# A float32 three-layer transformer block on one core: the low parts of the second layer's queries and keys are written by GpSimd instead of VectorE

## Chip, cores and metric

One core of a Trainium2 chip runs the whole program in one launch. The metric is the device time of one execution in microseconds (us), lower is better; the kernel before has a median of 2296.82 us over three runs.

## What is computed

The input is a sequence of 512 tokens of width 1024. Three layers follow one another, each with a mixing part and a feed-forward part (width 2816, with a convolution over three tokens): layer 0 mixes by a block attention and a top-k attention, layer 1 by the dilated attention below, and the third ("block 2") by a window attention, a global attention and a gated recurrence, merged by gates. The change is in layer 1 (the second causal layer), of which this is the part that matters:

```python
h = rmsnorm(x, attn_norm[1])
qc, kc, vc = split_cols(h @ w_in_odd[0], [1024, 1024, 1024])   # 16 heads of 64
for window, dilation in ((128, 1), (512, 4), (2048, 16)):
    logits = q @ k.T * 64 ** -0.5 + bias_of_distance           # only keys of this pattern
    o, lse = softmax(logits) @ v, logsumexp(logits)
mixed = sum over the patterns of softmax(lse) * o
x = x + mixed @ w_o[1]
```

The kernel computes the three patterns as one attention: a table of the bias by distance holds the logarithm of how many patterns contain a distance.

## The kernel before, in words

**Split numbers.** TensorE multiplies in a reduced form of float32. Where precision matters, a float32 matrix is held as two, a high part (the value rounded by a copy to float32r) and a low part (the value less its high part), and a product is three matmuls: high by high, low by high, high by low (lines 487 to 489). A weight tile is loaded by the sync queue (SP) into `raw`, ScalarE copies its high part to `wH` (`ac_high`, line 469), VectorE subtracts to get its low part `wL` (`ve_low`, line 474), and SP reloads `raw` once the low part is there.

**Lanes.** Each engine has a program of its own (`tensor_program`, `vector_program`, ...), and engines meet only at semaphores. A `Signal` gives each step a count; a wait for a step is a wait for its count. Inside a layer's attention, two streams of work are laid side by side: the *fill* (`pe_fill`, `ac_fill`, `ve_fill`, `sp_fill`: units of 128 output columns of a projection, 8 ticks each, a tick being three matmuls of 512 columns) and the *steps* (`pe_pairs`, `ac_pairs`, `ve_pairs`: 32 steps, a pair of heads and a block of 128 queries each). `follow` walks both by a fixed order (`layer_order`): in layer 1 84 ticks first, then per step half of the step, ticks, the other half, ticks. The order of each engine's instructions is therefore fixed by hand.

**Layer 1's queries and keys.** There are eight pairs of heads, p = 0 to 7; below, "pair p" means the two heads 2p and 2p + 1. For each, two units make the query (q) and the key (k), 128 rows (two heads of 64) by 512 tokens:

1. TensorE ends the unit's 24 matmuls in a PSUM bank.
2. VectorE multiplies by the token's norm factor and writes the full value to `qk` (lines 1001 and 1004, signal `qk_s`).
3. ScalarE copies the high part to `qr` or `kHr` (line 930, in `ac_fill`, at tick 1 of the next unit; signal `qk_h`).
4. VectorE subtracts the high part from the full one and writes the low part to `qr` or `kLr` (line 976, in `ve_fill`, at tick 3 of the next unit; signal `ev_v`). This is what the change moves.
5. TensorE computes the scores of a pair at its steps 4p to 4p + 3, in two groups, by three small matmuls per head and block (line 1433): query low by key high, query high by key high, query high by key low in some order. It waits for both low parts ahead of the first matmul of a group.

Further, per step: VectorE adds the bias from `tm` and takes the row minimum (line 1517, scores are negated), ScalarE takes the exponential with its sum (line 1479), VectorE takes the reciprocal and scales (lines 1525, 1532), TensorE turns the probabilities (line 1465), ScalarE copies them to `PT` (line 1491), and once per pair TensorE multiplies them by the values (line 1450), ScalarE and VectorE write the result's two parts (`mixH`, `mixL`, lines 1484, 1507). The pair order of blocks is 3, 1, 2, 0, so the steps' rows are 512, 256, 384 and 128 wide.

The full values `qk` have one buffer for queries and one for keys; VectorE waits, before it writes the next pair's, until the low part of the last has been made. `kHr` and `kLr` have two buffers each, the queries three.

**GpSimd** works in the feed-forward parts (lines 2017 and 2019: product and low part of the hidden activations) and in the sums of squares (line 536). It also waits in order: in `pool_program` the sums of squares for `ffn1` follow directly on layer 0's feed-forward.

Where `ev_v` is waited for by TensorE in `pe_pairs`:

```python
pe.wait_ge(*ev_v.at(qkv(a.layer, "q", p).n))
pe.wait_ge(*ev_v.at(qkv(a.layer, "k", p).n))
```

Of the kernel before, what the change touches and what calls it, by code (L numbers as in the profile page):

```python
# [8 lines left out]
F = mybir.dt.float32  # L9
R = mybir.dt.float32r  # L10
U8 = mybir.dt.uint8
ALU = mybir.AluOpType
# [137 lines left out]
def build_in(nc, t, out, ctx):  # L150
    signals = []

    def signal(name):
        signals.append(Signal(ctx.enter_context(nc.semaphore(name))))
        return signals[-1]
# [219 lines left out]
    def M(name, a=0, b=None):  # L375
# [26 lines left out]
    at_b = signal("at_b")  # L402
    at_s, at_bz, at_i, at_m, at_x, at_r, at_p, at_t, at_c, at_pv, at_fh, at_low = (
        signal("at_" + x) for x in ("s", "bz", "i", "m", "x", "r", "p", "t", "c", "pv", "fh", "low"))
    ah_p = signal("ah_p")
    up_s, rt_mm, rt_c = signal("up_s"), signal("rt_mm"), signal("rt_c")
    cv_a, cv_v, sg_a, sg_p, gh_s, gl_s = (signal(x) for x in ("cv_a", "cv_v", "sg_a", "sg_p", "gh_s", "gl_s"))
    sg2, sgv = signal("sg2"), signal("sgv")
# [353 lines left out]
    SPLIT = (1,)  # L762
# [20 lines left out]
    def is_split(x):  # L783
        return x.kind in ("q", "k") and x.layer in SPLIT
# [184 lines left out]
    def ve_fill(ve, layer):  # L969
        for x in fill[layer]:  # L970
            for i in range(x.ticks):
                if i == 3 and x.u and is_split(fill[layer][x.u - 1]):
                    y_ = fill[layer][x.u - 1]
                    full, high, low = split_of(y_)
                    ve.wait_ge(*qk_h.at(y_.n))
                    ve.do.tensor_tensor(low, full, high.bitcast(F), ALU.subtract).then_inc(*ev_v.up(y_.n))
                if i == x.ticks // 2 and x.u:
                    ve_low(ve, fill[layer][x.u - 1].n + 3)
                if i < x.ticks - 1:
                    yield  # L980
            if x.kind == "qi":
                for u in range(2):
                    r_, other = slice(64 * u, 64 * u + 64), slice(64 - 64 * u, 128 - 64 * u)
                    ve.wait_ge(*ev_a.at((x.n, u)))
                    ve.do.tensor_tensor(turned(qiS[x.c][other, u, :]), in_blocks(x.bank[r_, late]),
                                        turned(qiS[x.c][r_, u, :].bitcast(F)), ALU.subtract).then_inc(*ev_v.up((x.n, u) if u == 0 else x.n))
                if x.c == 1:
                    ve_index_factors(ve)
                elif x.c == 2:
                    ve_factor(ve, 0)  # L990
                elif x.c == 4:
                    ve_index_key(ve)
            elif x.kind in ("q", "k"):
                ve.wait_ge(*gemm.at(x.n))
                ve.wait_ge(*rs_s.at(f"attn{layer}"))
                if is_split(x):
                    if x.c:
                        ve.wait_ge(*ev_v.at(qkv(layer, x.kind, x.c - 1).n))
                    f_ = qk_full[x.kind == "k"]
                    if x.kind == "q":  # L1000
                        ve.do.scalar_tensor_tensor(turned(f_[:]), in_blocks(x.bank), -0.125, in_blocks(rs[:]),
                                                   ALU.mult, ALU.mult).then_inc(*qk_s.up(x.n))
                    else:
                        ve.do.tensor_tensor(f_[:], x.bank, rs[:], ALU.mult).then_inc(*qk_s.up(x.n))
                    yield
                    continue
                if x.c >= 3:
                    ve.wait_ge(*at_s.at((attn[layer].key, 4 * (x.c - 3) + 3)))
                if x.kind == "q":
                    ve.do.scalar_tensor_tensor(turned(qT[:, x.c % 3, :]), in_blocks(x.bank), -0.125, in_blocks(rs[:]),  # L1010
                                               ALU.mult, ALU.mult).then_inc(*ev_v.up(x.n))
                else:
                    ve.do.tensor_tensor(kT[:, x.c % 3, :], x.bank, rs[:], ALU.mult).then_inc(*ev_v.up(x.n))
            elif x.kind == "V" and x.u == 2:
                ve_factor(ve, 1)
            elif x.kind == "wo":
                if x.half and x.c:
                    ve_gain(ve, f"ffn{layer}", x.c - 1)
                ve_add(ve, (x.name, x.half), x.c, x.bank, x.n)
                if x.half and x.c == 7:  # L1020
                    ve_gain(ve, f"ffn{layer}", 7)
            if x.u == len(fill[layer]) - 1:
                ve_low(ve, x.n + 3)
            yield
# [386 lines left out]
    def pe_pairs(pe, a):  # L1411
        for s in range(35):
            if s < 32 and s % 4 < 2:
                p = s // 4
                these = (s, s + 1) if s % 4 == 0 else (s + 1, s + 2)
                if s == 0 and a.layer == 0:

                    pe.wait_ge(*sc_rl.at(23))
                elif s == 0:
                    values_ready(pe, 1, 7)  # L1420
                if s:
                    pe.wait_ge(*at_m.at((a.key, s - 1, 1)))
                if s and s % 4 == 0:

                    pe.wait_ge(*at_c.at((a.key, s - 2)))
                pe.wait_ge(*ev_v.at(qkv(a.layer, "q", p).n))
                pe.wait_ge(*ev_v.at(qkv(a.layer, "k", p).n))
                for q in these:
                    i = a.block_of(q)
                    for n_, (low, high) in enumerate(((0, kHr), (1, kHr), (0, kLr)) if a.layer in SPLIT else ()):  # L1430
                        for u in range(2):
                            r0 = 64 * u
                            ins = pe.do.matmul(a.score_at(q, u), q_half(p, low)[i][r0:r0 + 64, :],
                                               high[r0:r0 + 64, p % 2, :128 * (i + 1)], start=n_ == 0, stop=n_ == 2)
                    for u in range(0 if a.layer in SPLIT else 2):
                        r0 = 64 * u
                        ins = pe.do.matmul(a.score_at(q, u), qT[r0:r0 + 64, p % 3, i * 128:i * 128 + 128],
                                           kT[r0:r0 + 64, p % 3, :128 * (i + 1)], start=True, stop=True)
                    if q == s:
                        ins.then_inc(*at_s.up((a.key, q)))  # L1440
                ins.then_inc(*at_s.up((a.key, these[1])))
            if (p := a.end_of(s - 2)) is not None:
                if p >= 1:
                    pe.wait_ge(*at_low.at((a.key, p - 1)))
                values_ready(pe, a.layer, p)
                pe.wait_ge(*at_c.at((a.key, s - 2)))
                for b in range(4):
                    for u in range(2):
                        c0 = 64 * u
                        ins = pe.do.matmul(bank[7][c0:c0 + 64, 128 * b:], value_rows(a.layer, p, b)[:, c0:c0 + 64],  # L1450
                                           PT[:, u, b, 128 * b:], start=b == 0, stop=b == 3)
                ins.then_inc(*at_pv.up((a.key, p)))
            yield
            if 1 <= s <= 32:
                q = s - 1
                for u in range(2):
                    pe.wait_ge(*(ah_p if u in shared(a, q) else at_p).at((a.key, q, u)))
                if q:
                    pe.wait_ge(*at_c.at((a.key, q - 1)))
                if q % 4 == 0:  # L1460

                    pe.wait_ge(*at_m.at((a.key, q + 1, 1)))
                for u in range(2):
                    for b in range(a.block_of(q) + 1):
                        ins = pe.do.transpose(a.turns_of(q)[:, u, b, :], Pr[:, q % 2, u, b * 128:b * 128 + 128], ident)
                ins.then_inc(*at_t.up((a.key, q)))
            yield
# [101 lines left out]
    def ve_toeplitz(ve, a):  # L1569
        def bias(h, i, s, u):  # L1570
            if is_masked(a, s):
                ve.wait_ge(*at_bz.at((a.key, s, u)))
                return sq[u][:, :128 * (i + 1)]
            ve.wait_ge(*d_tm[h % 4].at((a.key, h)))
            return tm[h % 4][:, 384 - 128 * i:512]
        return bias

    def po_masked(po, a):
        steps = [s for s in range(32) if is_masked(a, s)]
# [1634 lines left out]
    def pool_program(po):  # L3214
        po.do.memset(ssum[:], 0.0).then_inc(*warm_s.up(0))
        po_masked(po, E0)
        for m in range(8):
            po_squares(po, "ffn0", m)
        po_ffn(po, 0)
        for m in range(8):  # L3220
            po_squares(po, "ffn1", m)
        po_ffn(po, 1)
        po_block2(po)
        po_recurrence(po)
        po_merge(po)
        po_ffn(po, 2)
        po_half_square(po, "final", 6, 1)
# [181 lines left out]
```

## Time and profile before

| what | value |
|---|---|
| median of 3 runs | 2296.82 us (2296.67 to 2296.83) |
| the profiled execution | 2296.94 us |
| its span (first to last instruction) | 2294.9 us |
| TensorE (PE) busy | 2282.8 us, 99% |
| VectorE (DVE) busy | 1430.7 us, 62% |
| ScalarE (ACT) busy | 1100.1 us, 48% |
| GpSimd (POOL) busy | 373.2 us, 16% |
| layer 1's score steps | about 728 to 862 us of the span |

The profile lists each instruction with its start and duration. In a list of instructions in order of time, the columns are: start in us from the beginning of the span, duration in us (of a merged row, the whole), engine, line of the kernel, operation, output and inputs, count, and in brackets the idle time of the engine before it with what released it. Matmuls are pipelined: one of 512 columns is shown 0.39 us long, but the next starts 0.23 us after it, so that "busy" hides gaps of TensorE shorter than about 0.2 us, and starts must be compared. Consecutive instructions of VectorE and ScalarE are shown to overlap by some 0.08 us in the same way. PEld is the loading of TensorE's weights.

### The profile page before, as it was taken

To read this page: it belongs to the slowest core of one execution; us is meant where nothing else is said; L and a number is where in the kernel's file an instruction comes from. 1 tells how busy PE (TensorE), PEld (TensorE's weight loads), DVE (VectorE), ACT (ScalarE), POOL (GpSimd) and SP (SyncE) were. 2 spreads that over 40 slices of the span, in tenths; PEclk is the share of its full clock that TensorE was granted. 3 is DMA by queue.
4 is the path that set the end of the run, shared out by engine and by line. 5 is a ranking of instruction groups with operands and counts; after the bars stand their busy time and mean duration, and the time that the engine had idled before them with its cause. 6 is when DMAs were issued, how large, how long until landed. Compare 5 with 4: busy or idle time off the path is not lost. (4 is left out here: it accounts for less than half of the span.)

```text
span 2294.9 us, 30317 instructions
## 1 busy us (share of the span) xinstructions
PE 2282.8 (99%) x11906; PEld 1880.9 (82%) x11906; DVE 1430.7 (62%) x2317; ACT 1100.1 (48%) x1785; POOL 373.2 (16%) x280
## 2 busy tenths in 40 slices
PE   9999999999999999999999999999999999999998
PEld 8877788888888777888888878888888889888887
DVE  7887569858654666773677475557778335543543
ACT  6566554324434554542444366775555234432442
POOL 0002222202220001221222130001102122220222
PEclk9999999999999999999999999999999999999999
DMA  5222244433423223443342231011112432332231
GB/s 192 74 83 83 56 165 139 164 107 123 153 87 101 83 65 123 162 167 119 111 158 98 92 105 57 11 49 56 56 51 74 129 109 89 110 102 92 92 113 62
DMA packets 70221, 233.04 MB, mean 102 GB/s; under 512 B 8032, under 2 KB 10208, under 8 KB 69952
## 3 DMA queue, kind: packets, MB, share of 16 engines
q1 hardware_dynamic: 70080, 231.11, 30.4%
q8 instruction: 95, 1.56, 0.3%
q14 instruction: 46, 0.38, 0.1%
HBM read 224.18 MB, written 4.28 MB: 100 GB/s over the span
## 5 line engine op out<-in xcount | busy, mean ns | idle before, releaser
L487 PE MATMUL psum<-hH,wH 128*128 128x512 f32 (+1 forms) x1840 | 731.8, 398 | 0.5 <-DVE hL L641 0.5
L489 PE MATMUL psum<-hH,wL 128*128 128x512 f32 (+1 forms) x1840 | 714.3, 388 | 0.0
L488 PE MATMUL psum<-hL,wH 128*128 128x512 f32 (+1 forms) x1840 | 713.9, 388 | 0.0
L474 DVE TENSOR_TENSOR wL<-raw,wH 128x1024 fp32r<-128x1024 f32 (+2 forms) x353 | 443.9, 1258 | 361.9 <-ACT wH L469 360.8
L469 ACT ACTIVATE wH<-raw 128x1024 fp32r<-128x1024 f32 (+2 forms) x353 | 363.6, 1031 | 503.7 <-PE psum L489 476.8
L487 PEld LDWEIGHTS psum<-hH,wH 128*128 128x128 f32 x1840 | 345.8, 188 | 71.9 <-issue 6.5
L489 PEld LDWEIGHTS psum<-hH,wL 128*128 128x128 f32 x1840 | 345.4, 188 | 71.0
L488 PEld LDWEIGHTS psum<-hL,wH 128*128 128x128 f32 x1840 | 346.1, 188 | 61.1 <-issue 0.5
L2017 POOL TENSOR_TENSOR sg<-sg,cv 128x512 f32<-128x512 f32 x66 | 95.2, 1442 | 676.7 <-ACT sg L1846 676.7
L487 PE MATMUL psum<-gH,wH 128*128 128x512 f32 x506 | 197.5, 390 | 0.0
L489 PE MATMUL psum<-gH,wL 128*128 128x512 f32 x506 | 196.8, 389 | 0.0
L488 PE MATMUL psum<-gL,wH 128*128 128x512 f32 x506 | 196.8, 389 | 0.0
L536 POOL TENSOR_TENSOR ssum<-ssum,sq 128x512 f32<-128x512 f32 (+1 forms) x44 | 64.8, 1472 | 394.6 <-ACT sq L529 393.5
L1618 DVE TENSOR_TENSOR XT<-psum,XT 128x512 f32<-128x512 f32 x64 | 44.1, 690 | 115.4 <-PE psum L489 115.3
L487 PEld LDWEIGHTS psum<-gH,wH 128*128 128x128 f32 x506 | 95.0, 188 | 20.0 <-issue 0.2
L488 PEld LDWEIGHTS psum<-gL,wH 128*128 128x128 f32 x506 | 95.0, 188 | 19.9 <-issue 0.2
L489 PEld LDWEIGHTS psum<-gH,wL 128*128 128x128 f32 x506 | 95.0, 188 | 19.7
L1846 ACT ACTIVATE sg<-cg 128x512 f32<-128x512 f32 x66 | 41.8, 633 | 132.7 <-DVE cg L1944 132.7
L1479 ACT ACTIVATE Pr<-Sp,mn 128x512 f32<-128x512 f32 (+3 forms) x128 | 70.9, 557 | 59.0 <-DVE mn L1517 58.8
L2019 POOL TENSOR_TENSOR gL<-sg,gH 128x512 fp32r<-128x512 f32 x66 | 87.9, 1332 | 49.1 <-ACT gH L1850 49.1
L1850 ACT ACTIVATE gH<-sg 128x512 fp32r<-128x512 f32 x66 | 41.8, 633 | 102.8 <-POOL sg L2017 102.8
L1935 DVE TENSOR_TENSOR hf<-psum,rs 128x512 f32<-128x512 f32 x88 | 60.5, 688 | 42.2 <-PE psum L489 26.3
(407 smaller groups left out, 3484.6 us busy)
## 6 DMA issues: line engine op xcount, KB each, us to landing
raw<-in_up SPq DMA_DIRECT2D x132, 512.0 KB, 3.3
raw<-in_dn SPq DMA_DIRECT2D x48, 704.0 KB, 4.0
raw<-in_win SPq DMA_DIRECT2D x56, 512.0 KB, 3.3
mbuf<-in_wmod SPq DMA_DIRECT2D x48, 512.0 KB, 3.3
raw<-in_we SPq DMA_DIRECT2D x33, 512.0 KB, 3.3
tm<-toep SPq DMA_DIRECT2D x32, 256.0 KB, 4.3
raw<-in_wo SPq DMA_DIRECT2D x32, 256.0 KB, 2.6
raw<-in_wq SPq DMA_DIRECT2D x16, 512.0 KB, 3.3
```

The costliest lines, as they stand in the source:

```text
L469: ac.do.activation(flat_of(wHb, n), flat_of(rawb, n), ACT.Copy).then_inc(*w_hi.up(n))
L474: ve.do.tensor_tensor(flat_of(wLb, n), flat_of(rawb, n), flat_of(wHb, n).bitcast(F), ALU.subtract).then_inc(*w_lo.up(n))
L487: pe.do.matmul(o, H[:, k, :], high(k), start=k == 0, stop=False)
L488: pe.do.matmul(o, H[:, k, :], low(k), start=False, stop=False)
L489: ins = pe.do.matmul(o, L[:, k, :], high(k), start=False, stop=k == kt - 1)
L536: lane.do.tensor_tensor(ssum[:, :n], ssum[:, :n], sq[k % 2][:, :n], ALU.add).then_inc(*own.up((z, k)))
L1479: ac.do.activation(Pr[:, s % 2, u, :W], Sp[:, u, :W], ACT.Exp, scale=-1.0, bias=mn[:, h:h + 1, i], accum_out=den[:, h:h + 1, i]).then_inc( ...
L1618: ve.do.tensor_tensor(xt(m), b, xt(m), ALU.add).then_inc(*x_s.up((key, m)))
L1846: ac.do.activation(sg[q][:], cg_[q][:], ACT.Silu).then_inc(*sg_a.up((layer, n)))
L1935: ve.do.tensor_tensor(of_[:], bank[b], rs[:], ALU.mult).then_inc(*up_s.up((layer, n, what)))
L2017: po.do.tensor_tensor(sg[q][:], sg[q][:], cv[q][:], ALU.mult).then_inc(*sg_p.up((layer, n)))
L2019: po.do.tensor_tensor(gL[:, j, :], sg[q][:], gH[:, j, :].bitcast(F), ALU.subtract).then_inc(*gl_s.up((layer, half, j)))
```

## The change

`ve_fill` no longer makes the low parts. A new function `po_lows` does it on GpSimd, for all sixteen of layer 1 (q and k of each pair in turn), with a signal `qk_l` of its own. It stands in `pool_program` between layer 0's feed-forward part and the sums of squares for layer 1's. TensorE in `pe_pairs`, and VectorE ahead of the next full value, wait for `qk_l` instead of `ev_v`. The operation, its operands and its result are the same. Layer 0 and block 2 are unchanged.

```diff
-    ah_p = signal("ah_p")
+    ah_p, qk_l = signal("ah_p"), signal("qk_l")
...
     def ve_fill(ve, layer):
         for x in fill[layer]:
             for i in range(x.ticks):
-                if i == 3 and x.u and is_split(fill[layer][x.u - 1]):
-                    y_ = fill[layer][x.u - 1]
-                    full, high, low = split_of(y_)
-                    ve.wait_ge(*qk_h.at(y_.n))
-                    ve.do.tensor_tensor(low, full, high.bitcast(F), ALU.subtract).then_inc(*ev_v.up(y_.n))
                 if i == x.ticks // 2 and x.u:
                     ve_low(ve, fill[layer][x.u - 1].n + 3)
...
                     if x.c:
-                        ve.wait_ge(*ev_v.at(qkv(layer, x.kind, x.c - 1).n))
+                        ve.wait_ge(*qk_l.at(qkv(layer, x.kind, x.c - 1).n))
...
-                pe.wait_ge(*ev_v.at(qkv(a.layer, "q", p).n))
-                pe.wait_ge(*ev_v.at(qkv(a.layer, "k", p).n))
+                ready = qk_l if a.layer in SPLIT else ev_v
+                pe.wait_ge(*ready.at(qkv(a.layer, "q", p).n))
+                pe.wait_ge(*ready.at(qkv(a.layer, "k", p).n))
...
+    def po_lows(po, a):
+
+        for p in range(8):
+            for kind in "qk":
+                x = qkv(a.layer, kind, p)
+                full, high, low = split_of(x)
+                po.wait_ge(*qk_h.at(x.n))
+                po.do.tensor_tensor(low, full, high.bitcast(F), ALU.subtract).then_inc(*qk_l.up(x.n))
...
         po_ffn(po, 0)
+        po_lows(po, C1)
         for m in range(8):
             po_squares(po, "ffn1", m)
```

## Rows read from the trace of the kernel before

**Rows 1.** The page's part 1: busy time, share of the span, instructions.

```profile
PE 2282.8 (99%) x11906; PEld 1880.9 (82%) x11906; DVE 1430.7 (62%) x2317; ACT 1100.1 (48%) x1785; POOL 373.2 (16%) x280
```

**Rows 2.** Busy time by stretch: pair 2's period, then the last period.

```profile
744.00:762.30 18.30, 18.25 (x108) 13.87 (x109) 12.22 (x35) 10.92 (x25) 0.00 (x0) 1.00 0.28 88
...
835.60:854.50 18.90, 18.32 (x111) 13.97 (x110) 12.03 (x37) 10.74 (x26) 0.00 (x0) 1.00 0.17 56
```

**Rows 3.** Line 976, the moved subtraction: ns min/median/max, first and last start.

```profile
L976 DVE TENSOR_TENSOR qr<-qk,qr x8: 682/684/691, 721.7 to 843.1; 128x512 fp32r<-128x512 f32 x8
L976 DVE TENSOR_TENSOR kLr<-qk,kHr x8: 682/684/693, 727.2 to 853.6; 128x512 fp32r<-128x512 f32 x8
```

**Rows 4.** TensorE in order of time, ahead of pairs 0, 1, 2 and 7.

```profile
727.81 0.39 PE L489 MATMUL psum<-hH,wL 128*128 128x512 f32 x1
728.13 0.73 PE L1433 MATMUL psum<-kHr,qr 64*128 64x512 f32 x4
...
743.49 0.40 PE L489 MATMUL psum<-hH,wL 128*128 128x512 f32 x1
743.94 0.72 PE L1433 MATMUL psum<-kHr,qr 64*128 64x512 f32 x4
...
756.85 0.60 PE L1465 MATMUL psum<-cn,Pr 128*128 128x128 f32 x4
...
762.30 0.73 PE L1433 MATMUL psum<-kHr,qr 64*128 64x512 f32 x4
...
854.47 0.73 PE L1433 MATMUL psum<-kHr,qr 64*128 64x512 f32 x4 [0.57 <-DVE kLr L976]
```

**Rows 5.** VectorE in order of time: pairs 0, 1 and 7.

```profile
727.19 0.69 DVE L976 TENSOR_TENSOR kLr<-qk,kHr 128x512 fp32r<-128x512 f32 x1 [0.98 <-ACT kHr L930]
...
742.71 0.48 DVE L1532 TENSOR_SCALAR Pr<-Pr,den 128x128 f32<-128x128 f32 x2
743.11 0.68 DVE L976 TENSOR_TENSOR kLr<-qk,kHr 128x512 fp32r<-128x512 f32 x1
...
852.64 0.48 DVE L1532 TENSOR_SCALAR Pr<-Pr,den 128x128 f32<-128x128 f32 x2
853.04 0.69 DVE L474 TENSOR_TENSOR wL<-raw,wH 128x512 fp32r<-128x512 f32 x1
853.64 0.68 DVE L976 TENSOR_TENSOR kLr<-qk,kHr 128x512 fp32r<-128x512 f32 x1
```

**Rows 6.** ScalarE in order of time: high parts and one copy beside them.

```profile
726.54 0.61 ACT L930 ACTIVATE kHr<-qk 128x512 fp32r<-128x512 f32 x1
...
742.31 0.61 ACT L930 ACTIVATE kHr<-qk 128x512 fp32r<-128x512 f32 x1
742.83 0.79 ACT L1491 ACTIVATE PT<-psum 128x768 f32<-128x768 f32 x1
...
750.59 0.61 ACT L930 ACTIVATE qr<-qk 128x512 fp32r<-128x512 f32 x1
...
852.24 0.61 ACT L930 ACTIVATE kHr<-qk 128x512 fp32r<-128x512 f32 x1
```

**Rows 7.** GpSimd's two lines of the feed-forward parts: ns min/median/max.

```profile
L2019 POOL TENSOR_TENSOR gL<-sg,gH x66: 1285/1298/1500, 332.5 to 2232.3; 128x512 fp32r<-128x512 f32 x66
L2017 POOL TENSOR_TENSOR sg<-sg,cv x66: 1285/1295/1608, 330.5 to 2230.3; 128x512 f32<-128x512 f32 x66
```

**Rows 8.** In order of time, layer 0's last norm sums: ScalarE, GpSimd, VectorE.

```profile
663.71 0.61 ACT L529 ACTIVATE sq<-XT 128x512 f32<-128x512 f32 x1
...
664.40 2.40 POOL L536 TENSOR_TENSOR ssum<-ssum,sq 128x512 f32<-128x512 f32 x1 [5.62 <-ACT sq L529]
...
664.37 1.28 DVE L1655 CUSTOM_DVE_ANT_0 mbuf<-mbuf,cbc,sm 128x1024 f32<-128x1024 f32 x1
...
665.57 1.78 DVE L641 SCALAR_TENSOR_TENSOR hL<-XT,sm,hH 128x512 fp32r<-128x512 f32 x1
```

**Rows 9.** Line 641 over the whole span: ns min/median/max.

```profile
L641 DVE SCALAR_TENSOR_TENSOR hL<-XT,sm,hH x32: 740/750/1778, 7.7 to 908.4; 128x512 fp32r<-128x512 f32 x32
```

## Prediction

> **What bounds the kernel now.** I read the busy shares first: TensorE is busy for 2282.8 of 2294.9 us and its clock is granted in full, so the reader should take TensorE as the bound everywhere and ask of a change only whether it takes gaps from TensorE or puts gaps in [rows 1]. Next the busy time by stretch through layer 1's score steps. A pair's period of 18.3 us has TensorE busy throughout and VectorE for 12.2 of it, GpSimd for nothing; only the last period shows a gap, 18.90 us with 18.32 busy [rows 2]. VectorE is thus a third idle where it is to be relieved, and no throughput of its own sets the pace there.
>
> Then TensorE's instructions in order of time, where starts must be compared, because its displayed durations overlap. The first score matmul of pair 0 starts 0.32 us after the start of the matmul ahead (727.81 to 728.13); for pair 1 it is 0.45 us (743.49 to 743.94) [rows 4]. So there is a small stall of about 0.13 us that no idle column shows. Its cause is the low part of the key: VectorE's subtraction starts at 743.11, takes 0.68 and ends at 743.79, and TensorE starts 0.15 us later [rows 4, 5]. Pair 7 repeats it openly: the subtraction ends at 854.32, TensorE starts at 854.47, again 0.15 later, with 0.57 us idle put down to `kLr` [rows 4, 5]. Pair 0 is the one with the condition just met: end 727.88, plus 0.15 is 728.03, and TensorE starts at 728.13 [rows 4, 5]. **The key's low part is the last thing to arrive for pairs 1 to 7, with no slack at all.** A slower maker of it is paid for directly.
>
> **The change, part by part.**
>
> *Removed from VectorE:* sixteen subtractions of 0.684 us, 10.9 us of busy time [rows 3]. Nothing waits on them but the scores, and VectorE's work after each is tied to TensorE or ScalarE; with 6 us idle per period, I take the relief at zero for TensorE. Its bound on the good side is the whole of the stall there is: 0.13 us for six pairs and 0.6 for pair 7, some 1.4 us.
>
> *The queries' low parts on GpSimd:* eight subtractions. Pair 2's high part ends at 751.20 (750.59 + 0.61) and the scores need it at 762.30 [rows 4, 6]. Even 2.4 us, the longest GpSimd subtraction or addition I saw of this size [rows 8], leaves over 8 us. If GpSimd gets between VectorE's two scalings of step 5 and holds one of them for 1.3 us, they are still done before 753, and the transposes that read them start at 756.85 [rows 4]. Price: nothing. If this cover went, each would cost like a key.
>
> *The keys' low parts on GpSimd:* eight subtractions, each on TensorE's path. The terms:
> - From the end of ScalarE's instruction to GpSimd's start: 0.08 us (664.32 to 664.40) [rows 8].
> - The duration. The same shape and types, a subtraction to float32r, takes 1.298 us in the median and 1.285 at the least over 66; the longest took 1.50, and the product beside it 1.61 [rows 7]. I take 1.29 and keep 1.61 as the upper end; it is nearest to the clean rows because few instructions of VectorE lie beside it.
> - What VectorE does meanwhile. At 664.40 a GpSimd addition starts while a VectorE instruction of 1.28 us with two inputs from SBUF has just begun; the addition takes 2.40 and ends at 666.80, which is 1.15 after that instruction's end (665.65). The VectorE instruction queued behind takes 1.78 us against a median of 0.75 [rows 8, 9]. So each holds the other off, a waiting GpSimd gets in ahead of VectorE's next, and the end is the later of start + 1.29 and VectorE's end + 1.15. For pair 1: ScalarE's high part ends at 742.92 (742.31 + 0.61), GpSimd starts at 743.00, VectorE's scaling `Pr` ends at 743.19 [rows 5, 6]; GpSimd ends at 743.19 + 1.15 = 744.34, that is 0.05 later than alone.
> - From its end to TensorE: 0.15 us as with VectorE's end [rows 4, 5], so 744.49, against 743.94 now: **+0.55 us**. No row shows GpSimd releasing the score matmuls; 0.05 less or more per pair is 0.4 us in all.
>
> The Trainium skill, page "SBUF — State Buffer", section "Who interferes with whom", says that VectorE's second pair of SBUF ports is shared with GpSimd under an exclusive lock; by that rule VectorE's queued instructions lose too, and the trace agrees. The page "GPSIMD Engine Reference", section 3.1, gives about 2.6 cycles per element for such an operation; an estimate from it is 1.11 us for 512 elements at 1.2 GHz before dispatch, by which the sum below would be 1.4 us smaller. The rows of this shape decide.
>
> Pairs 2 to 6 repeat pair 1's spacing (the next score start is 762.30, 18.36 later), so **six pairs give 6 x 0.55 = 3.3 us**. *Pair 0:* high part ends 727.15, GpSimd starts 727.23, ends 728.52, TensorE 728.67 against 728.13: **+0.54** [rows 4, 6]. VectorE is idle there, so nothing holds it. *Pair 7:* today VectorE makes a weight's low part first (853.04), and only then the key's (853.64) [rows 5]. GpSimd need not queue behind that: high part ends 852.85, GpSimd starts 852.93, the scaling ends 853.12, GpSimd 854.27, TensorE 854.42 against 854.47: **-0.05** [rows 4, 5, 6]. VectorE's weight part at 853.04 would be held instead, to about 854.9, and the residual addition behind it, which now ends at about the same time because the subtraction between them is gone.
>
> *Other waits.* TensorE's wait for the copy to `PT` ends 743.62 (742.83 + 0.79), close behind the present start, so it can't be the cause of the new stall [rows 6]. VectorE's new wait before the next full value is for a subtraction of some 8 to 18 us ago. The weight low parts on VectorE come up to 0.7 us sooner in the query and key units, and with them SP's reloads; no TensorE gap there is a weight's, so nothing follows. GpSimd's next task, the sums of squares of `ffn1`, begins long after pair 7. No DMA is added or moved.
>
> **Sum:** 0.54 + 3.3 - 0.05 = **+3.8 us** on the profiled execution of 2296.94 (span 2294.9 and 2.0 around it), that is 2300.7; the median of the runs stands 0.1 below that execution, so **2300.6 us**, 0.17% above. A measurement of this kernel can tell about 0.2%, 4.6 us.
>
> **The rivals.**
>
> *A. The forecast* (a stall per key, +3.4 to +4.5 us, as latencies come out 0.05 off): 0.62.
>
> *B. GpSimd is held off every time (ends slower by over 0.2%).* Place: the key's subtraction beside the two scalings and whatever VectorE starts next. It decides once a key's subtraction takes more than about 1.45 us, since 4.6 - 3.8 = 0.8 over eight pairs is 0.10 each, on top of the 1.34 of pair 1. At 1.61 us for all eight it is 7 x (1.61 - 1.34) + (1.61 - 1.29) = 2.2 more: +6.0, 2302.8 us. For it: in the feed-forward part up to 1.61 is seen [rows 7]. Against: after the scaling, VectorE has nothing to do until TensorE's scores come [rows 5]. 0.22, with latencies at their worse end counted in.
>
> *C. The stall is mostly given back.* If a wait further on (a reload, a sum, the values) has TensorE idle anyway, the time is +0 to +3, say 2298.5 us. For it: the profile leaves 12 us without TensorE. Against: these are start, end and waits on chains that TensorE itself starts, and they move with it [rows 1]. 0.12.
>
> *D. VectorE was the hidden pace (faster).* Place: its order of instructions between a key's product and the scores. If its queue were the bound, up to 10.9 us would come back, 2286 us; but GpSimd's subtraction ends later than VectorE's for all but pair 7, so at most the relief of 1.4 us is real, 2295.4. 0.03 for over 0.2% faster, and 0.01 for a smaller gain. That the change would do nothing is excluded: TensorE waits for the very signal that moves.
>
> **How the numbers follow.** The predicted time is A's, 2300.6. The range takes A whole, C from 2298.2 on and B to its price and a little over, 2303.0; left out are D (0.04), C's low part and what lies beyond B's price (0.12 together), so 0.16. Faster by over 0.2%: D's 0.03. Slower: B's 0.22 and 0.02 of A's upper edge, 0.24. The rest, 0.73, is within 0.2%.
>
> **What would show it.** The subtraction of `po_lows` on GpSimd, sixteen times, a key's at 1.29 to 1.35 us; the high part's end to GpSimd's start 0.08; TensorE's start at line 1433 0.15 after GpSimd's end, with an idle time of about 0.6 us before it that now shows in the row; the pairs' period 18.36 + 0.55 = 18.9 us, for every pair the same delay anew; all of the rest of the span shifted by 3.8 us and otherwise as it was. It would be wrong if the periods stay at 18.36, if GpSimd's rows are 1.6 us, or if TensorE's wait moves to another releaser.

## The result and the profile after

The changed kernel takes 2300.34 us in the median of 22 runs (2300.05 to 2300.81), the kernel before 2296.82 us in 22 runs beside it (2296.61 to 2297.16). The ratio is 1.0015, 95% interval 1.0009 to 1.0021. That is +3.5 us; the forecast was +3.8 us and 2300.6 us.

The profiled execution has a span of 2298.6 us, 3.7 more than before. The page's busy times, which answer to [rows 1]:

```profile
PE 2282.7 (99%) x11906; PEld 1881.0 (82%) x11906; DVE 1429.9 (62%) x2301; ACT 1100.2 (48%) x1785; POOL 394.0 (17%) x296
```

TensorE does the same instructions in the same busy time, so the 3.7 us are time without it. GpSimd has 16 instructions and 20.8 us more. VectorE has 16 fewer and is busy for only 0.8 us less, though the sixteen took 10.9: the rest has gone into its other instructions getting longer. Most of it is in the sixteen scalings of 128x256, beside which GpSimd makes the queries' low parts: 0.84 us in the mean where it was 0.35, 7.8 us together.

The moved subtraction by its line, 1581 now (ns min/median/max, first and last start), with who waited for it; it answers to [rows 3]:

```profile
L1581 POOL TENSOR_TENSOR qr<-qk,qr x8: 1276/1286/1812, 721.9 to 846.7; 128x512 fp32r<-128x512 f32 x8
L1581 POOL TENSOR_TENSOR kLr<-qk,kHr x8: 1280/1323/1328, 727.4 to 856.7; 128x512 fp32r<-128x512 f32 x8
...
  PE psum L1429: 4.3, 8
```

Line 1429 is the score matmul (1433 before). TensorE waited for a key's low part eight times, for 4.3 us together; before, the same view of its waits knew one such wait, of 0.6 us. In order of time, ahead of pairs 0, 1, 2, 6 and 7 (compare [rows 4]):

```profile
727.95 0.39 PE L489 MATMUL psum<-hH,wL 128*128 128x512 f32 x1
728.80 0.73 PE L1429 MATMUL psum<-kHr,qr 64*128 64x512 f32 x4 [0.46 <-POOL kLr L1581]
...
744.14 0.40 PE L489 MATMUL psum<-hH,wL 128*128 128x512 f32 x1
745.13 0.73 PE L1429 MATMUL psum<-kHr,qr 64*128 64x512 f32 x4 [0.59 <-POOL kLr L1581]
...
763.05 0.39 PE L489 MATMUL psum<-hH,wL 128*128 128x512 f32 x1
764.03 0.73 PE L1429 MATMUL psum<-kHr,qr 64*128 64x512 f32 x4 [0.59 <-POOL kLr L1581]
...
839.38 0.73 PE L1429 MATMUL psum<-kHr,qr 64*128 64x512 f32 x4 [0.51 <-POOL kLr L1581]
...
858.17 0.73 PE L1429 MATMUL psum<-kHr,qr 64*128 64x512 f32 x4 [0.51 <-POOL kLr L1581]
```

Read the starts, not the brackets. From the matmul ahead to the scores it is now 0.85 us for pair 0 (0.32 before), 0.99 for pair 1 (0.45) and 0.98 for pair 2; for pair 7 it is 0.89, from a matmul at 857.28, against 0.97 before. From pair 0's scores to pair 7's it is 129.37 us (858.17 - 728.80), and before it was 126.34 (854.47 - 728.13): 3.03 more, and with 0.53 for pair 0 itself 3.56 us. The rest of the 3.7, 0.14, was there before the changed stretch began.

### The profile page after: what moved, and what is told of

Same layout as the page of the kernel before. It is cut to its first block and busy times, and to the rows that moved or that the text cites. A ratio compares the mean times of both kernels' runs of the same rounds, so it can differ in the third digit from the quotient of the medians.

```text
span 2298.6 us, 30317 instructions
## 1 busy us (share of the span) xinstructions
PE 2282.7 (99%) x11906; PEld 1881.0 (82%) x11906; DVE 1429.9 (62%) x2301; ACT 1100.2 (48%) x1785; POOL 394.0 (17%) x296
```

## The experiments

Two theories stood after the result. By the **path theory** the cost is the later arrival of a key's low part at TensorE and nothing else. By the **contention theory** it comes from GpSimd and VectorE holding each other off at SBUF, so that all sixteen subtractions share in it. All times below are medians beside the kernel before on the same chip, whose medians there were 2296.92 us (33 runs) for keys alone, queries alone, halves and the first early version, 2296.77 (21 runs) for the other two early versions and the kernel that doubles every key, and 2296.70 (12 runs) for the kernels with 128 more columns and with pair 4 doubled.

### Keys alone, queries alone

```diff
 def po_lows(po, a):
-            for kind in "qk":
+            for kind in "k":      # "q" in the second kernel
```

The other kind stays where it was in `ve_fill`, at tick 3, with `ev_v`.

> Only the eight keys' low parts are made by GpSimd; the queries' go back to VectorE. Path theory (the cost is the key's low part arriving later, nothing else): 3.5 to 3.7 us above the kernel before, about 2300.4 us, TensorE idle before the first score matmul of each pair as in the changed kernel (0.85 to 0.99 us from start to start). Contention theory (GpSimd and VectorE hold each other off, and all sixteen subtractions cost): half of the 3.5 us comes back, about 2298.6 us.

> Only the eight queries' low parts are made by GpSimd; the keys' stay on VectorE. Path theory: within 0.2 us of the kernel before, 2296.8 us, although VectorE's pair of scalings is again held up from 0.62 to about 1.74 us each time. Contention theory: +1.8 us, about 2298.6 us.

Keys alone: 2300.20 us, ratio 1.0014 (1.0005 to 1.0024). That is +3.3 us, a little under the 3.5 to 3.7 expected, and the whole of the change's cost within the spread of the runs; the gaps ahead of the scores are the changed kernel's (0.84 to 0.98 us). Queries alone: 2296.74 us, ratio 1.0000 (0.9991 to 1.0009), none of it. Yet in the second kernel the two engines do hold each other off. Its VectorE, then its GpSimd, in order of time:

```profile
750.70 1.73 DVE L1533 TENSOR_SCALAR Pr<-Pr,den 128x256 f32<-128x256 f32 x2
...
751.00 1.29 POOL L1586 TENSOR_TENSOR qr<-qk,qr 128x512 fp32r<-128x512 f32 x1 [14.74 <-ACT qr L930]
```

The pair of scalings takes 1.73 us where it took 0.62 in the kernel before, and costs nothing, because the transposes that read it come 4 us later. This is also where VectorE's relief went: the subtractions left, and in seven of the eight pairs one scaling stood still for 1.1 us. The contention is real, but as a theory of the cost it falls.

### Halves: a key's low part shared out

```diff
 ve_fill, at tick 3, for a key:
+                        full, high, low = (z[:, 256:] for z in (full, high, low))
 po_lows, keys only:
+                full, high, low = (z[:, :256] for z in (full, high, low))
```

TensorE waits for both halves.

> Queries' low parts on VectorE; of each key's low part GpSimd makes columns 0 to 255 and VectorE columns 256 to 511, at the same point of its order. If the two engines could work side by side, the key's low part would come at about 743.75 in pair 1 and the time would be 0 to 0.6 us under the kernel before. If two-input instructions of the two exclude each other, as at 664.40 us of the kernel before, VectorE's half waits for GpSimd's (pair 1: GpSimd ends about 743.8, VectorE about 744.0, TensorE 744.15), +0.2 us a pair, +1.3 to +2 us in all, about 2298.4 us, with VectorE's half shown 0.7 us or longer instead of 0.42.

Measured: 2299.47 us, +2.55, ratio 1.0011 (1.0002 to 1.0020). The two do not work side by side. Pair 1, GpSimd, VectorE and TensorE:

```profile
743.09 0.78 POOL L1592 TENSOR_TENSOR kLr<-qk,kHr 128x256 fp32r<-128x256 f32 x1 [15.01 <-ACT kHr L930]
...
743.20 0.96 DVE L978 TENSOR_TENSOR kLr<-qk,kHr 128x256 fp32r<-128x256 f32 x1
...
743.58 0.40 PE L489 MATMUL psum<-hH,wL 128*128 128x512 f32 x1
744.41 0.73 PE L1439 MATMUL psum<-kHr,qr 64*128 64x512 f32 x4 [0.44 <-DVE kLr L978]
```

VectorE's half takes 0.96 us and ends at 744.16, 0.29 after GpSimd's end at 743.87. In pair 0 VectorE's half started first, and there it was GpSimd's that stood still, 0.98 us instead of 0.78, VectorE's line first:

```profile
727.06 0.43 DVE L978 TENSOR_TENSOR kLr<-qk,kHr 128x256 fp32r<-128x256 f32 x1 [0.98 <-ACT kHr L930]
...
727.11 0.98 POOL L1592 TENSOR_TENSOR kLr<-qk,kHr 128x256 fp32r<-128x256 f32 x1 [54.34 <-ACT kHr L930]
```

The cost was 0.5 us above the upper end of what was expected. The rows show two things that were not reckoned with. TensorE starts 0.25 us after the end of VectorE's half in pairs 1 to 7, not 0.15. It now waits on three signals ahead of these matmuls, GpSimd's last; in pair 0, where GpSimd's half was the last to end, it started 0.14 after it. That fits one more wait costing 0.1 us, but it was not tried by itself. And in pair 7 GpSimd's half also held up VectorE's weight part (1.23 us, 0.69 before), behind which VectorE's half queued:

```profile
855.40 1.23 DVE L474 TENSOR_TENSOR wL<-raw,wH 128x512 fp32r<-128x512 f32 x1
856.55 0.41 DVE L978 TENSOR_TENSOR kLr<-qk,kHr 128x256 fp32r<-128x256 f32 x1
```

### One more subtraction per key

```diff
 po_lows:
+                if kind == "k":      # "and p == 4" in the third kernel
+                    po.do.tensor_tensor(low, full, high.bitcast(F), ALU.subtract).then_inc(*qk_x.up(x.n))
+                    po.wait_ge(*qk_x.at(x.n))
                 po.do.tensor_tensor(low, full, high.bitcast(F), ALU.subtract).then_inc(*qk_l.up(x.n))
```

The first kernel doubles it for all eight, the second repeats 128 of the 512 columns only (`[:, 0:128]` of all three), the third doubles it for pair 4 alone.

> The changed kernel, with each key's low part made twice by GpSimd, the second after the first, and only the second signalled. Path theory: each of the eight keys arrives one more subtraction (1.28 us) and one wait of GpSimd on itself (0.05 to 0.1 us) later, 8 x 1.35 = 10.8 us on top of the changed kernel's, about 2311.1 us. If part of the waiting is given back later or by ScalarE's and VectorE's work running ahead, less than that; below 2308 us the path theory would be wrong.

Measured: 2314.39 us (5 runs, 2312.79 to 2315.74), ratio 1.0075 (1.0063 to 1.0088): 14.1 us above the changed kernel, not 10.8. Per pair the extra is as expected: from the matmul ahead to pair 1's scores it is now 2.33 us, from 745.19 to 747.52, and 2.30 ahead of pair 2, against 0.99 and 0.98. Only pair 7 has more, 2.58 against 0.89, because VectorE's weight part had got in between GpSimd's two subtractions and held the second (VectorE, then GpSimd):

```profile
869.04 1.77 DVE L474 TENSOR_TENSOR wL<-raw,wH 128x512 fp32r<-128x512 f32 x1
...
870.35 1.59 POOL L1584 TENSOR_TENSOR kLr<-qk,kHr 128x512 fp32r<-128x512 f32 x1
```

The eight gaps together grew by 11.1 us. The 3 us over came from somewhere else. Busy time and granted clock of this kernel by stretches of 5 us; the figure behind the engines, before DMA share and GB/s, is the clock as a share of the full one:

```profile
743.00:748.00 5.00, 3.07 (x19) 2.35 (x19) 0.98 (x7) 2.32 (x7) 2.59 (x2) 1.00 0.00 1
748.00:753.00 5.00, 5.00 (x24) 3.89 (x22) 3.41 (x8) 1.90 (x5) 0.00 (x0) 0.66 0.20 63
753.00:758.00 5.00, 5.00 (x36) 3.14 (x35) 3.43 (x9) 3.22 (x7) 1.28 (x1) 1.00 0.47 150
```

Right behind the gap the granted clock is 0.66 for 5 us, and the matmuls show it:

```profile
748.77 0.50 PE L487 MATMUL psum<-hH,wH 128*128 128x512 f32 x1
...
749.92 0.63 PE L487 MATMUL psum<-hH,wH 128*128 128x512 f32 x1
750.35 0.63 PE L488 MATMUL psum<-hL,wH 128*128 128x512 f32 x1
...
752.75 0.39 PE L487 MATMUL psum<-hH,wH 128*128 128x512 f32 x1
752.98 0.39 PE L488 MATMUL psum<-hL,wH 128*128 128x512 f32 x1
```

From 0.23 us apart they go to 0.43 and back: TensorE ran at 1.2 GHz from about 749.1 to 752.5 us and at 2.4 around it. In the profiled execution this came behind the gaps of pairs 1, 2 and 7, at some 1.5 us each: from pair 1's scores to pair 2's it is 21.77 us, and from pair 4's to pair 5's, without it, 20.21. The other five gaps, 2.19 to 2.31 us long, passed at the full clock. Three times 1.5 and the 11.1 make 15.6; this execution stands 15.3 above the changed kernel's profiled one (2315.74 and 2300.45). Hence two more kernels, to part the gap from the clock.

> The changed kernel, with 128 of the 512 columns of each key's low part made once more by GpSimd ahead of the whole. By the trend of its rows (256 columns 0.74 to 0.81 us, 384 about 1.0) the extra subtraction takes about 0.5 to 0.55 us and the wait on itself 0.08, so each key is 0.6 us later. Path theory, clock at full: 8 x 0.6 = 4.8 us on top of the changed kernel's 2300.3, 2305.1 us, start to start 1.6 us at each pair. If gaps of this length already lower TensorE's clock, some microseconds more, with a granted clock under 1.00 in the stretches after a pair's stall.

Measured: 2304.95 us (2304.59 to 2305.47), ratio 1.0036 (1.0022 to 1.0049): +4.6 us on the changed kernel, or 0.58 a pair. The extra subtraction took 0.46 or 0.51 us and the wait on itself 0.08. The gaps grew by 0.52 to 0.58 us in seven pairs and by 0.87 in pair 7 (to 1.76, the whole subtraction again held by VectorE's weight part, 1.60 us), 4.6 us together. Pair 2's gap is 1.50 us:

```profile
764.56 0.39 PE L489 MATMUL psum<-hH,wL 128*128 128x512 f32 x1
766.06 0.74 PE L1429 MATMUL psum<-kHr,qr 64*128 64x512 f32 x4 [1.11 <-POOL kLr L1586]
```

The granted clock is 1.00 in every stretch of 20 us from 728 to 888. At this length the price of lateness is one for one: nothing is given back later.

> The changed kernel, with the key's low part made twice for one pair only, pair 4. Path theory: 1.31 us on top of the changed kernel's 2300.3 (what one more subtraction added per pair in the run that doubled all), 2301.6 us. If a single gap of 2.3 us lowers TensorE's clock as it did behind three of the eight in that run, up to 1.7 us more, 2303.3 us, and some runs of the one and some of the other kind.

Measured: 2303.04 us (8 runs). They fall into two groups, 2301.39 and 2301.54, and six from 2302.96 to 2303.29: 1.1 us above the changed kernel, and 1.6 us more. The profiled execution is one of the second kind, at 2303.22:

```profile
800.00:805.00 5.00, 3.07 (x19) 2.27 (x18) 1.38 (x5) 1.07 (x3) 2.59 (x2) 0.95 0.02 3
805.00:810.00 5.00, 5.00 (x25) 3.79 (x23) 3.28 (x8) 2.45 (x6) 0.00 (x0) 0.71 0.47 143
```

Pair 4's gap is 2.32 us where it was 0.97, and from its scores to pair 5's it is 20.43 us where it was 18.86: 1.57 us more, the price of the stretch at the low clock. So a single gap of 2.3 us costs its own extra 1.1 to 1.35 us, and in this execution a stretch at the low clock on top. That the five others near 2303.1 had the same stretch, and the two near 2301.5 had none, is inferred from their times; they were not profiled. Why two of eight escaped stays open.

### The high part earlier

If what counts is when the key's low part arrives, making its predecessor earlier must help, whichever engine makes it. ScalarE's high part of a key stood behind two exponentials ([rows 6]: it starts at 742.31, with the full value there since 741.21). It was moved ahead of them:

```diff
 ac_fill:
-                if i == 1 and x.u and is_split(before_):
+                if i == 1 and x.u and is_split(before_) and before_.kind == "q":
...
             ac_high(ac, x.n + 3)
+            if is_split(x) and x.kind == "k":
+                ac_qk_high(ac, x)    # the same copy, waits included
```

That is the first kernel, on top of the changed one. The second applies it to the kernel before and makes VectorE's low part of a key at tick 1 instead of 3, ahead of the reciprocal. The third is the first with pair 0's key on VectorE, at tick 1.

> The changed kernel, with ScalarE's high part of a key moved ahead of the two exponentials that it stood behind (right after its weight copy of the same unit). Path theory: the high part ends about 742.2 instead of 742.92 in pair 1, GpSimd about 743.6, TensorE needs it at 743.8: the stall goes for pairs 1 to 7 (start to start 0.32 us) and stays at about 0.85 for pair 0; sum against the kernel before +0.5 - 0.8 - 0.65 = -0.9 us, about 2295.9 us. Rival (the copy to PT or the scalings, now held by GpSimd, take the stall's place): no less than 2296.8 us.

> The kernel before (all low parts on VectorE), with ScalarE's high part of a key ahead of the two exponentials and VectorE's low part of a key ahead of its reciprocal, in an idle stretch of 0.9 us. Path theory: no stall before the first score matmul of any pair (0.32 us from start to start), so the kernel before less 0.13 x 6 + 0.65 = 1.4 us, 2295.4 us. Rival (VectorE's busy time is what counts and the move of work to GpSimd helps once the wait is gone): no faster than the early version with GpSimd, 2295.8 us.

> The early version with GpSimd, but the first pair's key on VectorE, since that pair has no exponentials to be moved ahead of. Path theory: the last stall (0.53 us at pair 0) goes too, about 0.5 us under the early version with GpSimd and equal to the early version on VectorE: 2295.3 us. Relief theory: below the early version on VectorE by more than 0.5 us, since VectorE has 10 us less to do.

Measured: 2295.80 us (ratio 0.9996, 0.9987 to 1.0005), 2295.58 us (0.9995, 0.9986 to 1.0004) and 2295.38 us (0.9994, 0.9985 to 1.0003). The intervals of the ratios take in 1, but the runs don't overlap: 2295.62 to 2296.31, 2295.41 to 2296.11 and 2295.20 to 2295.76, against 2296.44 to 2297.38 and 2296.45 to 2297.19 of the kernel before. Expected were 2295.9, 2295.4 and 2295.3 us. In the first, pair 2 reads, ScalarE, GpSimd and TensorE:

```profile
760.12 0.61 ACT L927 ACTIVATE kHr<-qk 128x512 fp32r<-128x512 f32 x1
...
760.81 1.29 POOL L1586 TENSOR_TENSOR kLr<-qk,kHr 128x512 fp32r<-128x512 f32 x1 [8.03 <-ACT kHr L927]
...
762.08 0.39 PE L489 MATMUL psum<-hH,wL 128*128 128x512 f32 x1
762.40 0.73 PE L1434 MATMUL psum<-kHr,qr 64*128 64x512 f32 x4
```

GpSimd's 1.29 us is unchanged and ends at 762.10, the scores start 0.32 us after the matmul ahead, and the stall is gone: the changed kernel loses 4.5 us by this one move. Only pair 0 keeps its 0.85 us there. In the second kernel the profile knows no wait of TensorE in the whole stretch from 720 to 870 us, and the scores start 0.31 to 0.33 us after the matmul ahead in all eight pairs. The third is 0.4 us under the first (0.3 if each is taken against the kernel before beside it), near the 0.5 that pair 0's stall asked for. It is 0.2 under the second; the ranges overlap, and where these 0.2 us come from stays open. The more than 0.5 us of the relief theory did not come. That theory had less to offer than it seems: VectorE is busy for 94.4 us from 728 to 868 us in the third kernel and for 95.7 in the second, since the held scalings take back most of the subtractions' 10 us.

## Why the prediction was right

**What bounds it.** The reading that a key's low part arrived with no slack for pairs 1 to 7 held: lateness was paid one for one at every pair, and the version on VectorE that brings it earlier gained 1.2 us over the kernel before. The forecast gave the whole of the stall there was as 1.4 us, from pair 1's 0.13 taken six times. The starts of the kernel before show less in the other pairs: the gap ahead of the scores is 0.45 us for pair 1, 0.43 for pairs 2 to 5 and 0.37 for pair 6, so that the stalls beyond 0.32 are 0.62 us, and 1.27 with pair 7's 0.65. That is what came back.

**The terms of a key.** High part's end to GpSimd's start: forecast 0.08; after, pair 7's high part ends at 856.63 and GpSimd starts at 856.70, 0.07. Duration: forecast 1.34 with VectorE's scaling beside it and 1.29 without; measured a median of 1.323, and 1.28 for pair 0. GpSimd's end to TensorE's start: forecast 0.15 from VectorE's; measured 0.15 (728.65 to 728.80) and 0.14 (744.99 to 745.13).

**The sum.** Pair 0 +0.54 forecast, +0.53 measured. Pairs 1 to 6 +0.55 each: +0.54 and +0.55 for pairs 1 and 2, 3.11 for all six (3.03 from pair 0 to pair 7, plus the 0.08 of pair 7). Pair 7 -0.05: -0.08. Together 3.56 us by the starts, against 3.8. The missing 0.2 is the six pairs' average of 0.52: in pair 3, for one, GpSimd was first and took 1.28, and it was VectorE's scalings that were held (1.50 us for the two instead of 0.48). For pair 1 the forecast's rule of the end, 1.15 us after VectorE's, came out to the hundredth: the scalings end at 743.84, GpSimd at 744.99.

**Pair 7** went as argued: the waiting GpSimd got in ahead of VectorE's next instruction, whose weight part then took 1.77 us instead of 0.69, with the residual addition behind it:

```profile
856.41 0.48 DVE L1528 TENSOR_SCALAR Pr<-Pr,den 128x128 f32<-128x128 f32 x2
856.81 1.77 DVE L474 TENSOR_TENSOR wL<-raw,wH 128x512 fp32r<-128x512 f32 x1
858.50 0.68 DVE L1623 TENSOR_TENSOR XT<-psum,XT 128x512 f32<-128x512 f32 x1
```

**The queries** cost nothing, as forecast, the scaling held in between included (1.73 us in the run of the queries alone). The relief of VectorE, put at nothing for TensorE, hardly was one: its busy time fell by 0.8 us and not by 10.9. The forecast named two of these holds (a scaling beside a query's subtraction, pair 7's weight part) but never set them against the relief.

**The other cases.** B (GpSimd held off every time to 1.6 us) did not come: no key's subtraction took over 1.328 us. C (given back later) did not either; in the run with 128 more columns the gaps grew by 4.6 us and 4.6 us came out at the end. D (VectorE the hidden pace) is excluded by the second early version: with the key's low part in time no wait of TensorE was left in the stretch, at a gain of 1.2 us. The queries alone say less on it than their unchanged time suggests, since VectorE was not relieved there (busy 1432.4 us, 1430.7 before). The 1.11 us that the forecast worked out from the Trainium skill, page "GPSIMD Engine Reference", section 3.1, before dispatch, was not what a key took; the trace's 1.28 to 1.33 decides.

**What the forecast did not reach:** it put no bound on the one-for-one price of lateness. That price held up to gaps of 1.5 us, and of 1.76 once; at 2.3 the clock joined in.

## What to carry to other kernels

Ask of work that is moved to an idle engine not how busy the old engine is but when its result is needed: compare starts on the bound engine, since a displayed busy share of 99% hid a stall of 0.13 us per pair, and the slower engine's extra 0.6 us is paid wherever the slack is zero. Where one operation of a chain has no slack, look at what stands ahead of its predecessor in that engine's fixed order; here moving one copy ahead of two exponentials was worth 4.5 us on the changed kernel, where the choice of engine had cost 3.5. And what has 8 us of slack may go to the slower engine for nothing, even if it holds the faster one up.

One way out was not tried. TensorE waits for the key's low part ahead of the whole group of score matmuls, but the first four of them read only the high part: in the changed kernel pair 1's scores start at 745.13 and the first matmul that reads `kLr` at 745.67. An estimate from these two starts is that a wait placed only there could hide up to 0.54 us of each pair's stall; no run here shows it.

## What the runs showed that was not expected

TensorE's granted clock fell behind single gaps far shorter than a pair's period. With a gap of 2.3 us ahead of one pair's scores and full work on either side, it stood at 1.2 GHz for some 3.4 us in the profiled execution, and by their times in five more of eight, at about 1.6 us each; with gaps of about 1.5 us at every pair, the longest 1.76, it stayed at 2.4 GHz throughout the stretch in the profiled execution, and five runs lay within 0.9 us of each other. Gaps of 2.2 to 2.6 us at all eight pairs spread five runs over 2.95 us.

GpSimd's subtraction to float32r took 0.46 us for 128 columns and 1.28 for 512 with VectorE out of its way, and 0.51, 0.78 and 1.33 for 128, 256 and 512 beside the end of VectorE's scalings. An estimate from the first two is 2.1 ns a column and 0.2 us fixed. A subtraction with two inputs in SBUF on VectorE and a one-input scaling there both stood still behind it (0.43 became 0.96, and 0.62 for two became 1.73), and GpSimd's behind VectorE's where that was first (0.78 became 0.98). So sharing the keys' subtractions out to the two engines gained only 0.7 us on the kernel in which GpSimd made all of them (2300.20 to 2299.47).
